# Expert items with casts, subtractions and short copies interleaved by half units, and the token list kept in two steps

## The diff under test

On ScalarE and VectorE the work on a weight unit is placed by single halves instead of pairs, with the short copies between them; the last half of an item, (5, 1), moves behind the second gated activation. VectorE copies the fetched list to a buffer `kept` early in the item (`keep_list`), and from there to `cur` later (`take_list`); GpSimd's next fetch waits for the first copy and for its own earlier row fetches, and it no longer waits for the output additions at the end of an item but ahead of the next ones. On TensorE a unit's full-float32 matmuls wait for the activations' copies (`xf`, `af`), and the wait for their rests (`xr`, `ar`) stands behind them, ahead of the split products. The arithmetic is the same. Left out of the diff are the declarations of `kept`, `kept2` and `list_kept`, and the same rewriting of VectorE's `make_rests(w, u)` to `make_rest(w, u, t)`.

```diff
...
+                if not (isinstance(w, int) and w == 0):
+                    pool.wait_ge(x_in, 16 * w)
+                    pool.wait_ge(x2_in, 16 * w)
                 pool.dma_start(nxt[:, :], S["list"][bass.ds(w * NT, P), :]).then_inc(list_in, 16)
...
             def body(w, first):
-                pool.wait_ge(cur_ready, w + 1)
+                pool.wait_ge(list_kept, w + 1)
                 pool.wait_ge(xt_ready, 2 * w + 2)
                 if first:
                     pool.wait_ge(x2_ready, 1)
                 fetch(w + 1)
                 pool.wait_ge(y_done, 2 * w + 2)
                 pool.wait_ge(y2_done, w + 1)
+                if not first:
+                    pool.wait_ge(y_out, 32 * w)
                 held(pool, pool_held)
                 nc.gpsimd.indirect_dma_start(out=S["r1"], out_offset=bass.IndirectOffsetOnAxis(ap=cur[:, 1:2].bitcast(U32), axis=0),
                                              in_=y_rows[:, :], in_offset=None, compute_op=ALU.add).then_inc(y_out, 16)
                 nc.gpsimd.indirect_dma_start(out=S["r1"].rearrange("n (g q) -> (n g) q", g=GR),
                                              out_offset=bass.IndirectOffsetOnAxis(ap=at2_u[:, 0:1], axis=0),
                                              in_=y_rows2[:, :], in_offset=None, compute_op=ALU.add).then_inc(y_out, 16)
-                pool.wait_ge(y_out, 32 * (w + 1))
             nc.gpsimd.memset(x_rows[:, :], 0.0).then_inc(rows_clear, 1)
...
             fetch(0)
-            loop(pool, body)
-
+            n = loop(pool, body)
+            pool.wait_ge(y_out, 32 * n)
             pool.wait_ge(list_in, 16)
         @block.scalar
         def _(act):
-            def make_leads(w, u):
-                for t in range(2):
-                    h = 2 * u + t
-                    if not (isinstance(w, int) and w == 0 and h < SLOTS):
-                        act.wait_ge(half_free, 12 * w + h - SLOTS + 1)
-                    act.wait_ge(w_in[u][t], 16 * (w + 1))
-                    if u >= 4 and t == 0:
-                        act.wait_ge(w_in[u][1], 16 * (w + 1))
-                    nc.scalar.copy(lead[h % SLOTS], raw(u, t, slice(0, SPLIT))).then_inc(lead_done, 1)
+            def make_lead(w, u, t):
+                h = 2 * u + t
+                if not (isinstance(w, int) and w == 0 and h < SLOTS):
+                    act.wait_ge(half_free, 12 * w + h - SLOTS + 1)
+                act.wait_ge(w_in[u][t], 16 * (w + 1))
+                if u >= 4 and t == 0:
+                    act.wait_ge(w_in[u][1], 16 * (w + 1))
+                nc.scalar.copy(lead[h % SLOTS], raw(u, t, slice(0, SPLIT))).then_inc(lead_done, 1)
...
                 before = None if first else item_class(act, w - 1)
+                if first:
+                    turned_rows(w)
+                make_lead(w, 0, 0)
                 if not first:
-                    make_leads(w, 0)
                     turned_a(w - 1, 1)
+                make_lead(w, 0, 1)
+                if first:
+                    act.wait_ge(bias_done, 3)
+                else:
                     turned_rows(w)
                     turned_a2(w - 1, before)
-                else:
-                    turned_rows(w)
-                    make_leads(w, 0)
-                    act.wait_ge(bias_done, 3)
-                make_leads(w, 1)
+                make_lead(w, 1, 0)
+                make_lead(w, 1, 1)
                 if not first:
...
                 held(act, act_held)
-                make_leads(w, 2)
-                make_leads(w, 3)
+                make_lead(w, 2, 0)
+                make_lead(w, 2, 1)
+                make_lead(w, 3, 0)
                 sigmoid(w, first, 0)
-                make_leads(w, 4)
+                make_lead(w, 3, 1)
+                make_lead(w, 4, 0)
                 turned_a(w, 0)
-                make_leads(w, 5)
+                make_lead(w, 4, 1)
+                make_lead(w, 5, 0)
                 sigmoid(w, first, 1)
...
                 held(act, act_held)
+                make_lead(w, 5, 1)
...
-            def take_list(w, first):
+            def keep_list(w, first):
+
                 dve.wait_ge(list_in, 16 * (w + 1))
                 dve.wait_ge(list2_in, 16 * GR * (w + 1))
+                if not first:
+                    dve.wait_ge(cur_ready, w)
+                v.tensor_copy(kept[:, :].bitcast(U32), nxt[:, :].bitcast(U32))
+                v.tensor_copy(kept2[:, :].bitcast(U32), nxt2[:, :].bitcast(U32)).then_inc(list_kept, 1)
+
+            def take_list(w, first):
                 if not first:
                     dve.wait_ge(y_out, 32 * w)
                     dve.wait_ge(y_done, 2 * w)
                     dve.wait_ge(y2_done, w)
-                v.tensor_copy(cur[:, :].bitcast(U32), nxt[:, :].bitcast(U32))
-                v.tensor_copy(at2[:, :], nxt2[:, 1:2].bitcast(U32)).then_inc(at_step, 1)
+                dve.wait_ge(list_kept, w + 1)
+                v.tensor_copy(cur[:, :].bitcast(U32), kept[:, :].bitcast(U32))
+                v.tensor_copy(at2[:, :], kept2[:, 1:2].bitcast(U32)).then_inc(at_step, 1)
                 dve.wait_ge(at_step, 2 * w + 1)
                 v.scalar_tensor_tensor(at2[:, :], at2[:, :], float(GR), row_e[:, 2:3], ALU.mult, ALU.add).then_inc(at_step, 1)
                 dve.wait_ge(at_step, 2 * w + 2)
                 v.tensor_copy(at2_u[:, :], at2[:, :])
-                v.tensor_copy(cur2[:, :].bitcast(U32), nxt2[:, :].bitcast(U32)).then_inc(cur_ready, 1)
+                v.tensor_copy(cur2[:, :].bitcast(U32), kept2[:, :].bitcast(U32)).then_inc(cur_ready, 1)
...
                 more = item_class(dve, w)
+                if first:
+                    rest_rows(w)
+                make_rest(w, 0, 0)
                 if not first:
-                    make_rests(w, 0)
                     rest_a(w - 1, 1)
-                    rest_rows(w)
+                make_rest(w, 0, 1)
+                if first:
+                    for k in range(TOP):
+                        dve.wait_ge(list_out[k], 16 * TT)
                 else:
                     rest_rows(w)
-                    make_rests(w, 0)
-                    for k in range(TOP):
-                        dve.wait_ge(list_out[k], 16 * TT)
-                make_rests(w, 1)
-                make_rests(w, 2)
+                make_rest(w, 1, 0)
+                keep_list(w, first)
+                make_rest(w, 1, 1)
+                make_rest(w, 2, 0)
                 selectors(w, first)
-                make_rests(w, 3)
+                make_rest(w, 2, 1)
+                make_rest(w, 3, 0)
+                gated(w, first, 0)
+                make_rest(w, 3, 1)
+                make_rest(w, 4, 0)
                 take_list(w, first)
-                gated(w, first, 0)
-                make_rests(w, 4)
                 rest_a(w, 0)
-                make_rests(w, 5)
+                make_rest(w, 4, 1)
+                make_rest(w, 5, 0)
                 gated(w, first, 1)
                 gated_more(w, more)
+                make_rest(w, 5, 1)
...
                         last.then_inc(unit_free, 1)
+                pe.wait_ge(split_done, n)
                 for t in range(2):
...
                     u = 2 * h + q
-                    unit(w, u, xf[:, q, :], xl[:, q], xr[:, q], q == 0, (psb[2 * h][:, :], psb[2 * h + 1][:, :]), before=u == 1 and not more)
+                    unit(w, u, xf[:, q, :], xl[:, q], xr[:, q], q == 0, (psb[2 * h][:, :], psb[2 * h + 1][:, :]),
+                         xr_done, 2 * w + 1 + q, before=u == 1 and not more)
                     if more:
...
                 pe.wait_ge(xf_done, 2 * w + 2)
-                pe.wait_ge(xr_done, 2 * w + 2)
+                pe.wait_ge(xr_done, 2 * w + 1)
                 gate_up(w, 0, first, more)
                 gate_up(w, 1, first, more)
                 if not more:
                     pe.sem_inc(gu2_ready, 1)
                 y = (psb[4][:, :], psb[5][:, :])
                 pe.wait_ge(af_done, 2 * w + 1)
-                pe.wait_ge(ar_done, 2 * w + 1)
                 if not first:
                     pe.wait_ge(y_done, 2 * w)
-                unit(w, 4, af[:, 0, :], al[:, 0], ar[:, 0], True, y)
+                unit(w, 4, af[:, 0, :], al[:, 0], ar[:, 0], True, y, ar_done, 2 * w + 1)
                 turn_a(w, 1, more)
...
                 pe.wait_ge(af_done, 2 * w + 2)
-                pe.wait_ge(ar_done, 2 * w + 2)
-                unit(w, 5, af[:, 1, :], al[:, 1], ar[:, 1], False, y)
+                unit(w, 5, af[:, 1, :], al[:, 1], ar[:, 1], False, y, ar_done, 2 * w + 2)
                 last = mm(y[0], sel[:, 0, :], bias_d[:, 0:HALF], start=False, stop=True)
...
```

More of the change, by code:

```diff
@@ L1324, in experts @@
         limits = sb("limits", [P, 2])
-        nxt, nxt2, cur, cur2 = (sb(n, [P, REC]) for n in ("nxt", "nxt2", "cur", "cur2"))
+        nxt, nxt2, kept, kept2, cur, cur2 = (sb(n, [P, REC]) for n in ("nxt", "nxt2", "kept", "kept2", "cur", "cur2"))
```

(8 more changed lines are left out.)

## The computation

```python
def moe(h, w_router, b_router, w_gate, b_gate, w_up, b_up, w_down, b_down):
    ...
    weights = jax.nn.softmax(top_val, axis=-1)
    ...
    g = lax.ragged_dot(xs, w_gate, sizes) + b_gate[e_sorted]
    u = lax.ragged_dot(xs, w_up, sizes) + b_up[e_sorted]
    g = jnp.minimum(g, SWIGLU_LIMIT)
    u = jnp.clip(u, -SWIGLU_LIMIT, SWIGLU_LIMIT)
    a = (u + 1.0) * (g * jax.nn.sigmoid(SWIGLU_ALPHA * g))
    ys = lax.ragged_dot(a, w_down, sizes) + b_down[e_sorted]
    ...
    out = jnp.einsum('tk,tkd->td', weights.astype(y.dtype), y)
```

## Baseline

| | before |
|---|---|
| median of 3 runs | 3046.3 us (3046.05 to 3054.22) |
| profiled execution, its own time | 3050.7 us |
| span of that execution | 3048.7 us |
| TensorE (PE) busy | 2725.3 us, 89% |
| VectorE (DVE) busy | 1917.2 us, 63% |
| ScalarE (ACT) busy | 1156.0 us, 38% |
| GpSimd (POOL) busy | 483.0 us, 16% |
| granted TensorE clock, mean of the core | 0.945 |
| items in the loop | 34 (136 gate transfers, four an item) |

### One profiled run, no edit

One profiled execution on the slowest core, in us unless ns is written; L12 is line 12 of the kernel. 1 busy time (PEld: TensorE's weight loads), 2 busy tenths in 40 slices (PEclk: granted clock), 3 DMA queues, 4 the chain that ended last, 5 costly groups with the idle time before them and its releaser, 6 DMA issues. The chain is left out here.

```text
span 3048.7 us, 37760 instructions
## 1 busy us (share of the span) xinstructions
PE 2725.3 (89%) x12424; PEld 1760.4 (58%) x12425; DVE 1917.2 (63%) x3197; ACT 1156.0 (38%) x1501; POOL 483.0 (16%) x503
## 2 busy tenths in 40 slices
PE   1887999999999996698999999999999999999968
PEld 1464544444476475365665666666666666666656
DVE  3753589999578656365665656555665656666636
ACT  3201431111234211354554545445554545555522
POOL 0000025110000200411121211112111111211210
PEclk9958999999999897899999999999999999999989
DMA  3353001011100533778796969778787777988742
GB/s 95 49 76 95 28 28 49 28 55 63 56 1 1 162 112 107 224 277 290 264 332 234 353 227 341 251 273 301 283 305 272 270 245 273 330 303 288 244 147 90
DMA packets 277366, 565.60 MB, mean 186 GB/s; under 512 B 48963, under 2 KB 64837, under 8 KB 277285
## 3 DMA queue, kind: packets, MB, share of 16 engines
q1 hardware_dynamic: 239908, 515.50, 48.2%
q0 software_dynamic: 23760, 41.54, 5.9%
q10 hardware_dynamic: 13616, 7.50, 1.1%
HBM read 518.51 MB, written 52.12 MB: 187 GB/s over the span
## 5 line engine op out<-in xcount | busy, mean ns | idle before, releaser
L1508 ACT CAST d_leads<-ring 128x1536 fp32r<-128x1536 f32 x272 | 400.8, 1479 | 510.3 <-PE banks L1838 510.3
L1631 DVE TENSOR_TENSOR rest_y<-ring,d_leads 128x1536 fp32r<-128x1536 f32 x136 | 239.1, 1759 | 286.6 <-ACT d_leads L1508 286.6
L1836 PE MATMUL banks<-d_leads,d_xl 128*128 128x512 f32 x816 | 376.4, 461 | 0.0
L1631 DVE TENSOR_TENSOR d_rests<-ring,d_leads 128x1536 fp32r<-128x1536 f32 x136 | 236.0, 1757 | 202.9 <-ACT d_leads L1508 202.9
L1837 PE MATMUL banks<-d_leads,d_xr 128*128 128x512 f32 x816 | 318.9, 391 | 0.0
L1508 ACT CAST d_leads<-d_w_d 128x1536 fp32r<-128x1536 f32 x136 | 201.2, 1480 | 193.0 <-PE banks L1838 193.0
L1829 PE MATMUL banks<-ring,d_xf 128*128 128x512 f32 x544 | 264.4, 609 | 2.6 <-issue 2.6
L1829 PE MATMUL banks<-d_w_d,d_af 128*128 128x512 f32 x272 | 152.7, 690 | 98.0 <-issue 98.0
L923 PE MATMUL banks<-hT,b_wring 128*128 128x512 f32 x512 | 222.3, 592 | 0.0
L1836 PE MATMUL banks<-d_leads,d_al 128*128 128x512 f32 x408 | 202.5, 496 | 0.0
L1837 PEld LDWEIGHTS banks<-d_leads,d_xr 128*128 128x128 f32 x816 | 154.1, 189 | 61.9 <-issue 33.1
(11 more groups left out here) (412 smaller groups left out, 4805.3 us busy)
## 6 DMA issues: line engine op xcount, KB each, us to landing
ring<-w_gate SPq DMA_DIRECT2D x136, 1024.0 KB, 7.5
ring<-w_up SPq DMA_DIRECT2D x136, 1024.0 KB, 10.0
d_w_d<-w_down SPq DMA_DIRECT2D x136, 1024.0 KB, 7.2
b_wring<-w_in SPq DMA_DIRECT2D x7, 2048.0 KB, 7.7
a_x_all<-x SPq DMA_DIRECT2D x8, 512.0 KB, 11.5
s_mix_s<-b_buf SPq DMA_DIRECT2D x16, 256.0 KB, 2.0
s_gate_a<-b_buf SPq DMA_DIRECT2D x16, 256.0 KB, 2.0
c_gate<-s_gate_a SPq DMA_DIRECT2D x16, 256.0 KB, 2.8
```

The source lines that it names most:

```text
L1508: nc.scalar.copy(lead[h % SLOTS], raw(u, t, slice(0, SPLIT))).then_inc(lead_done, 1)
L1631: v.tensor_tensor(rest[h % SLOTS], raw(u, t, slice(0, SPLIT)), lead[h % SLOTS].bitcast(F32), ALU.subtract).then_inc(rest_done, 1)
L1836: mm(to[t], l[:, k, :], lead[h % SLOTS][:, k, :], start=False, stop=False)
```

## A guess before measuring

The prediction took TensorE to bound the expert loop. From 3046 us it took 79 us of idle time and 30 us of slow clock and added 3 us for extra waits: 2940 us, range 2908 to 2978.

## Timing with the edit

Faster: a run takes 4.6% less time than it did.

The changed kernel took 2905.4 us (median of 4 runs, 2904.21 to 2907.36) against 3046.2 us for the kernel before (also 4 runs now): a ratio of 0.9538, 95% interval 0.9513 to 0.9563, 141 us less. Its profiled execution has a span of 2905.4 us. First the page of the changed kernel: the share of each engine, then groups of instructions.

The account below looks back on a forecast made before the run.

Parts of the forecast that it names:

- slow clock: TensorE in the expert loop: clock falls to 0.50 after a gap, some 45 us lost, about 30 us expected back.
- Main cause: Ahead of unit 5: TensorE waits for the rest of the hidden activations behind two weight subtractions; 79 us go.
- the gap: TensorE's idle time before unit 5's full-float32 matmuls: 98.0 us over 34 items, 2.9 us each.
- the remainder: Ahead of unit 5: 0.4 us left in a plain item, 0.9 in a "more" item, 19 us in all.
- TensorE's extra waits: The added wait of each unit on TensorE: perhaps 3 us more in all.
- The other moves: List, selectors and later weight halves: fall in slack, as weights are cast several us before TensorE needs them.

## Afterwards

### Why the prediction was right in its direction and too slow in its time

The forecast was 2940 us, in a range from 2908 to 2978; 2905.4 us lies just below it. It took 79 us of idle time and 30 us of slow clock off 3046 us and added 3 us, 106 us in all; 141 us were measured.

**Main cause: right, and shown.** The kernel became faster because TensorE no longer idles ahead of unit 5, the second half of the down product (98.0 us before, 0.0 after), and no longer runs at half clock behind that wait (33 to 39 us). The forecast said that TensorE idled 2.9 us an item ahead of unit 5 because VectorE finished two weight subtractions before it made the rest of the hidden activations; and that moving the short work between the two halves, and letting the full-float32 matmuls start without the rest, would close the gap. With these two edits alone on the kernel before, the time was 2907.1 us. Either edit alone gave about two thirds of the time: 2950.5 us with the short work moved between the halves on ScalarE and VectorE, 2951.8 us with TensorE's waits split. The two overlap, in part because each alone cuts the wait to under 1.5 us and so already brings the clock back to 0.99 or 1.00, which can come back only once.

**The step that failed: the remainder.** The forecast left 19 us of the gap standing and added 3 us for TensorE's extra waits, on the ground that ScalarE's copies of the activations were "still behind the transposes", and that in "more" items, those with 32 further tokens, the postponed last half of the weights, (5, 1), came between. Both remainders measured 0. The copies wait only for the transposes of the hidden activations, not for the transposes of the next rows that TensorE runs after them. The kernel before shows it too, in the item that the forecast read: the transposes of the hidden activations (L1818) ended at 2145.33 us, and the copies began at 2146.55, when ScalarE was through with two casts.

```profile
2143.78 2.86 ACT L1508 CAST d_leads<-ring 128x1536 fp32r<-128x1536 f32 x2 [1.06 <-PE banks L1838]
...
2144.73 0.60 PE L1818 MATMUL banks<-ident,d_a_rows 128*128 128x128 f32 x4
```

In a "more" item of the changed kernel these transposes ended at 2070.82 us and the copies at 2071.50, while TensorE was busy with other transposes to 2072.08; the rest was made by 2073.63, and the products that need it began at 2073.76. No price of the extra waits shows: TensorE is busy for the whole of two stretches of 400 us. With both terms at 0 the sum would have been 2918 us, inside the range; what took the result out of it are the next two points.

**The clock: mechanism right, taken too small.** The forecast put the loss to the slow clock at 45 us (3% of 1650 us, its own figures, is 50) and, without a reason, 30 us of it as coming back. With three useless matmuls set into the gap of the kernel before, so that TensorE was busy in it and nothing useful started earlier, the time went from 3045.9 to 3012.8 us and the clock in the item loop from 0.97 to 1.00. In the profiled executions the loop went from 1628.3 to 1589.6 us. So the slow clock cost 33 us by the medians and 39 us by the traces, and nearly all of it came back. Before, in 20 of the 33 items with a wait of 2.7 to 3.1 us the four instructions of unit 5 behind it took 2.4 to 3.8 us, and in 13 they took 1.95 or 1.96. One of the 20:

```profile
2195.08 3.13 PE L1829 MATMUL banks<-d_w_d,d_af 128*128 128x512 f32 x4 [3.03 <-issue]
```

The granted clock was 0.50 (1.2 GHz) behind that wait. With waits of 0.5 to 1.4 us in the same place, which each of the two edits alone left, unit 5 was slow in no item. The Trainium skill says the same of the mechanism ("TensorE: Matmul & The Clock Gate", section "HAM oscillation — how this bites in real kernels"): a wait of TensorE that recurs once an iteration is paid a second time in matmuls at half clock. This case's traces agree on the second payment, but not on its coming every time: it came in 20 of 33 items.

**The worth of the gap: 4 us more than its idle time.** From the kernel with the filled gap to the changed one the item loop went from 1589.6 to 1487.0 us, so closing the gap was worth 103 us beside the clock. Idle time in the loop fell by 98.8 us (from 102.4 to 3.6). The other 4 us are an estimate from the records: without a gap, the records of unit 5 begin before those of the transposes end, by 0.14 us in a plain item and 0.07 in a "more" item, and such a stretch is counted once where it was counted twice. By the medians the gap is worth 107 us (3012.8 to 2905.4), but the two kernels were not timed side by side, and the figure is uncertain by some 7 us.

**The other moves.** The forecast put the list and the halves inside the item down as slack. For the kernel as changed that held: without them the two edits gave 2907.1 us. It doesn't hold for the list by itself: with the changed order, in which VectorE takes the list late, and the list taken in one step, TensorE waited 65.3 us in 21 items for the rows of the next one, and the kernel took 3007.8 us.

By the traces, 102.6 us of gap and 38.7 us of clock make the 141.3 us by which the loop, and the kernel, became shorter. Against the forecast the missing 35 us are the 19 and the 3 that measured 0, some 9 us of clock, and the 4 us of overlap.

### What to carry to other kernels

Where a bottleneck engine idles at one place in every iteration, read what stands in the helper engines' in-order queues ahead of the short instruction that it waits for, and put that instruction ahead of the long ones that nobody needs yet. Split the wait too: let the part of the work that needs the early product start before the late one is there. Price what remains by what each piece waits for, not by all that TensorE does ahead of it, and add the slow clock that a recurring wait can bring: here waits of 2.7 to 3.1 us brought it in 20 of 33 items, waits of up to 1.4 us in none.

### What the runs showed of the hardware

- The same wait does not always slow the clock. Waits of 2.7 to 3.1 us brought it down in 20 of 33 items. With waits of at most 0.8 us or of at most 1.4 us in every item, the granted clock was 1.00 in every stretch shown, and unit 5 was slow in none.
- Work of no use pays where TensorE would idle: three matmuls an item that compute nothing made the kernel 33 us faster (3045.9 to 3012.8 us); six, which were longer than the wait, made it 32 us slower.
- A full-float32 matmul stands in the trace as two instructions of 0.44 us each from start to start; six of them held TensorE for 5.25 us and not 2.6.
- With TensorE busy all the time, the DMA share in the item loop rose from 0.84 to 0.86 in the stretch from 1700 us, and the trace names no wait for weights. The one idle stretch of the loop, 3.6 us ahead of a first matmul with `xf` early in it, has no releaser named ("issue").
